# The mixer's query side on the 208 rows needed later, as plain fp32 products

**Trace summary.** One profiled execution on the slowest core, in us unless ns is written; L12 is line 12 of the kernel. 1 busy time (PEld: TensorE's weight loads), 2 busy tenths in 40 slices (PEclk: granted clock), 3 DMA queues, 4 the chain that ended last, 5 costly groups with the idle time before them and its releaser, 6 DMA issues.

```text
span 759.4 us, 12637 instructions; the slowest of 8 cores (736.8 to 759.4 us)
## 1 busy us (share of the span) xinstructions
PE 659.1 (87%) x4790; PEld 567.0 (75%) x4790; DVE 554.9 (73%) x1280; ACT 367.2 (48%) x741; POOL 127.9 (17%) x173
## 2 busy tenths in 40 slices
PE   7999999999999989799999899999998997133234
PEld 6899999988888845799999899999997764000001
DVE  3589899789899956667755988878887755747432
ACT  3664444567787626346546655545556561210001
POOL 2010030001000000000110111111000114857670
PEclk8988888888899999899999999999999999555555
DMA  8776599435453234764444799999864566999995
GB/s 228 209 209 175 166 236 274 122 79 159 109 150 105 88 110 142 208 190 135 140 148 130 226 313 306 287 300 306 282 204 130 192 230 223 270 338 323 320 319 207
DMA packets 43596, 157.31 MB, mean 207 GB/s; under 512 B 5392, under 2 KB 5872, under 8 KB 43152
## 3 DMA queue, kind: packets, MB, share of 16 engines
q1 hardware_dynamic: 26400, 95.17, 40.9%
q0 software_dynamic: 17136, 61.34, 26.6%
HBM read 155.28 MB, written 0.16 MB: 205 GB/s over the span
## 4 chain that ended last, share of the span: by engine, by line
PE 71%; POOL 8%; DMA 8%; DVE 7%; ACT 3%; issue 3%; another core or an unknown queue 1%; POOLq 0%; SPq 0%; DVEq 0%; ACTq 0%
PE bank L418 11%; PE bank L419 11%; PE bank L420 11%; PE bank L425 10%; POOL arena L1223 7%; PE bank L427 5%; DMA arena<-in_ev,arena 4%; DMA ring_raw<-in_stream 3%; PE bank L454 3%; DVE arena L1774 3%; PE bank L620 2%; DVE ring_lo L1703 1%; PE bank L632 1%; PE bank L446 1%; PE bank L649 1%
## 5 line engine op out<-in xcount | busy, mean ns | idle before, releaser
L1703 DVE TENSOR_TENSOR ring_lo<-ring_raw,ring_hi 128x1024 fp32r<-128x1024 f32 x167 | 203.1, 1222 | 75.3 <-ACT ring_hi L1234 75.1
L1234 ACT ACTIVATE ring_hi<-ring_raw 128x1024 fp32r<-128x1024 f32 (+1 forms) x179 | 177.9, 998 | 110.3 <-DMA ring_raw<-in_stream 52.3
L418 PE MATMUL bank<-operand_parts,ring_hi 128*128 128x256 f32 (+1 forms) x536 | 161.1, 301 | 1.3 <-DVE ring_lo L1703 1.3
L419 PE MATMUL bank<-operand_parts,ring_hi 128*128 128x256 f32 (+1 forms) x536 | 157.3, 293 | 0.0
L420 PE MATMUL bank<-operand_parts,ring_lo 128*128 128x256 f32 (+1 forms) x536 | 157.1, 293 | 0.0
L425 PE MATMUL bank<-operand_parts,ring_hi 128*128 128x416 f32 x416 | 127.6, 369 | 0.2 <-DVE ring_lo L1703 0.2
L418 PEld LDWEIGHTS bank<-operand_parts,ring_hi 128*128 128x128 f32 x536 | 110.9, 207 | 8.9 <-issue 7.0
L419 PEld LDWEIGHTS bank<-operand_parts,ring_hi 128*128 128x128 f32 x536 | 111.1, 207 | 0.6 <-issue 0.2
L420 PEld LDWEIGHTS bank<-operand_parts,ring_lo 128*128 128x128 f32 x536 | 110.9, 207 | 0.0
L427 PE MATMUL bank<-operand_parts,ring_lo 128*128 128x208 f32 x416 | 107.4, 258 | 0.0
L1774 DVE SCALAR_TENSOR_TENSOR arena<-arena 128x256 f32<-128x256 f32 x240 | 101.0, 480 | 1.5 <-ACT arena L1326 0.7
(11 more groups left out here) (358 smaller groups left out, 1060.7 us busy)
## 6 DMA issues: line engine op xcount, KB each, us to landing
ring_raw<-in_stream SPq DMA_DIRECT2D x179, 512.0 KB, 4.8
arena<-in_late POOLq DMA_DIRECT2D x32, 512.0 KB, 7.3
arena<-bias_rows POOLq DMA_DIRECT2D x8, 384.0 KB, 5.7
arena<-in_memT SPq DMA_DIRECT2D x2, 512.0 KB, 7.3
arena<-in_xT POOLq DMA_DIRECT2D x1, 1024.0 KB, 8.7
arena<-in_xr POOLq DMA_DIRECT2D x1, 1024.0 KB, 13.2
arena<-in_w POOLq DMA_DIRECT2D x2, 512.0 KB, 17.5
arena<-in_memT POOLq DMA_DIRECT2D x1, 1024.0 KB, 6.8
```

What stands on the lines that cost most here:

```text
L418: pe.matmul(out, wh, xh, start=start, stop=False, **kw)
L419: pe.matmul(out, wh, xl, start=False, stop=False, **kw)
L1234: act.activation(w_hi[:, slot, 0:n], raw[:, slot, 0:n], ACT.Copy).then_inc(hi_ready, 1)
L1703: dve.tensor_tensor(w_lo[:, slot, 0:n], raw[:, slot, 0:n], (raw if n == 1 else w_hi)[:, slot, 0:n].bitcast(F32), ALU.subtract)\
```

**Old kernel.**

- time, three runs: 755.01 us median (751.73 to 758.09)
- the profiled execution: span 759.4 us on core 3; the cores span 736.8 to 759.4 us
- busy, share of the span: TensorE 87%, VectorE 73%, ScalarE 48%, GpSimd 17%
- chain that ended last: TensorE 71%, GpSimd 8%, DMA 8%, VectorE 7%, ScalarE 3%
- 75 to 100 us: TensorE, VectorE, ScalarE busy; clock: 25.00, 22.72, 11.22 us; 0.81
- 225 to 250 us: the same: 25.00, 22.44, 20.46 us; 1.00
- 300 to 325 us: the same: 21.09, 16.19, 11.05 us; 0.86
- VectorE: low parts of the weights (L1703): 167 x 1.222 us = 203.1 us
- ScalarE: high parts (L1234): 179 instructions, 177.9 us
- VectorE: filter taps (L1774): 240 x 0.480 us = 101.0 us

**Computes.**

```python
def hybrid_mixer(h, ...):
    (u_conv, q, kc, vc, ks, vs, kw, vw, g_nsa_heads, g_conv, g_attn) = jnp.split(h @ w_in, SPLIT_POINTS, axis=-1)
    conv_out = conv_module(u_conv, ...)      # gate, 31-tap causal depthwise filter, layer norm, silu, v @ pw_w
    nsa_out = nsa_attention(q, kc, vc, ks, vs, kw, vw, g_nsa_heads, ...)   # 16 heads: compressed + selected + window
    y = jax.nn.sigmoid(g_conv) * conv_out + jax.nn.sigmoid(g_attn) * nsa_out
    return y @ w_out

def first_block(x, mem, ...):
    x = x + hybrid_mixer(rms_norm(x, norm_mix_g), ...)
    x = x + cross_attention(rms_norm(x, norm_x_g), mem, ...)
    x = x + swiglu(rms_norm(x, norm_ffn_g), ...)
    return rms_norm(x, final_norm_g)
```

**Patch.** The query side of the mixer (queries, gates, attention rows, the convolution behind its filter, the output projection) runs on 208 rows. Which rows those are differs by core, while the program is the same, so they are picked with 0/1 factors that each core gets as an input: ScalarE copies one choice times its mask, VectorE adds the others times theirs. This is done for the normed input (`own_x`), for the filtered convolution (`conv_own`, behind all taps) and for the mixer's sum (`mixing`, where halves change places for half of the cores). Queries, gate projections and both output projections, 41 units in all, are used raw. The output projection gives columns, so that the turn by the permutation and the statistics by rows go, and the residual `x2` comes in the new order. The position bias comes ready from the host per core instead of being made on the chip. The core's own rows are picked in the tail by `own_selected`.

```diff
-        RAW = {0, 1} | {U[name] + n for name in ("xkb", "xv", "xv1") ...}
+        RAW = {0, 1} | {U[name] + n for name in ("q", "gates", "gattn", "gconv", "xkb", "xv", "xv1", "pwout") ...}
...
             def gate_slot(n):
-                project_cols(U["gattn"] + n, 7 if n else 0, ("gate", n))
+                project_raw(U["gattn"] + n, 7 if n else 0, ("gate", n), own_x)
...
-            def rows_out(u, n, xh, xl, name, landed_bank):
+            def wout_unit(n):
+                u = pwout_unit(1, n)
+                raw_unit(u)
+                pe.wait_ge(y_ready, n + 1)
...
                 for b in range(4):
-                    m = rows_quarter(u % RING, b, xh, xl, n == 0, n == KC - 1)
+                    for k in range(2):
+                        c0 = slice((2 * b + k) * P, (2 * b + k + 1) * P)
+                        m = pe.matmul(bank[b][:, k * S:k * S + N], raw[:, u % RING, c0], mixing[:, n, :], ...)
...
-            turn_reordered()
             take(4, ("xq", 0))
             take(5, ("xq", 1))
             project_two(U["xq"], (4, 5), O_X)
-            spread(N_X)
+            norm_own_columns(N_X, "wout")
...
-            def load(u, slot, guarded):
-                if guarded:
-                    sp.wait_ge(lo_ready, u - RING + 1)
-                sp.dma_start(raw[:, slot, :], stream[u]).then_inc(landed[slot], 16)
+            def load(u):
+                before = u - RING
+                if before in RAW:
+                    sp.wait_ge(unit_done, before + 1)
+                elif before >= 0:
+                    sp.wait_ge(lo_ready, SPLITS[before])
+                sp.dma_start(raw[:, u % RING, :], stream[u]).then_inc(landed[u % RING], 16)
...
+            pool.wait_ge(conv_selected, 1)
+            pool.tensor_tensor(csum, conv_own[:, 0, :], conv_own[:, 1, :], ALU.add).then_inc(csum_seq, 1)
+            for c in range(2, KC - 2):
+                pool.wait_ge(csum_seq, c - 1)
+                pool.tensor_tensor(csum, csum, conv_own[:, c, :], ALU.add).then_inc(csum_seq, 1)
...
+            def kept(dst, source):
+                act.activation(dst[:, :, 0:192], source[:, :, 0:192], ACT.Copy, scale=side(FIRST_HALF))
+                return act.activation(dst[:, :, 192:N], source[:, :, 192 + TURN:S], ACT.Copy, scale=side(SECOND_HALF))
...
+            hi_to(U["xq"] + RING - 1)
+            summed_operand("wout", G_X)
...
+            def selected_rest(dst, source):
+                def moved(n0, n1, from_, mask):
+                    return dve.scalar_tensor_tensor(dst[:, :, n0:n1], from_, side(mask), dst[:, :, n0:n1], ALU.mult, ALU.add)
+                moved(0, HD, source[:, :, HD:P], SECOND_HALF)
+                ins = moved(REST, 192, source[:, :, P:S - 16], SECOND_HALF)
+                for r in range(4):
+                    if r:
+                        after(ins)
+                    moved(HD, REST, source[:, :, r:HD:4], EARLIER_RESIDUE + r)
+                    ins = moved(192, N, source[:, :, 192 + r::4], LATER_RESIDUE + r)
+                return ins
...
-                    some_taps(3 if u < U["kc"] and j % 2 == 0 else 6 if U["q"] + 2 <= u < U["q"] + 6 else 4)
+                if u == U["uconv"] + 6:
+                    dve.wait_ge(own_kept, 1)
+                    selected_rest(own_x, hf).then_inc(own_ready, 1)
+                elif u >= U["uconv"] + 2:
+                    some_taps(3 if u < U["kc"] and j % 2 == 0 else 5 if u in RAW else 4)
...
             some_taps(len(TAPS))
-            dve.wait_ge(csum_seq, 5)
+            for batch in range(2):
+                c = (slice(0, KC - 2), slice(KC - 2, KC))[batch]
+                dve.wait_ge(conv_kept, batch + 1)
+                ins = selected_rest(conv_own[:, c], cacc[:, c])
+                if batch == 0:
+                    ins.then_inc(conv_selected, 1)
...
+            def own_selected():
+                after(dve.tensor_scalar(own_sum, xc[:, :, 0:P:4], side(OWN_RESIDUE), None, ALU.mult))
+                for r in range(1, 4):
+                    ins = dve.scalar_tensor_tensor(own_sum, xc[:, :, r:P:4], side(OWN_RESIDUE + r), own_sum, ALU.mult, ALU.add)
...
```

More of the change, by code:

```diff
@@ L57 @@
 BATCH = 4
+QUERY_ROWS = (REST, P)
+QUERY_TILES = (slice(0, REST), slice(REST, N))
+CMP_SEEN = (7, NCMP)
+TURN = P - REST
+FIRST_HALF, SECOND_HALF, LATER_RESIDUE, EARLIER_RESIDUE, OWN_RESIDUE = 0, 1, 2, 6, 10
 STAGES = [("xk", 6), ("uconv", 16), ("kc", 2), ("vc", 2), ("q", 8), ("ks", 2), ("kw", 2), ("gates", 1), ("v", 4),
@@ L271, in build @@
         opnd_used = sem("opnd_used")
[L272 to L275, removed]
+        bias_in, bias_negated = [sem(f"bias_in{k}") for k in range(4)], sem("bias_negated")
         z_in = [sem("kc_shifted"), sem("vc_shifted")]
@@ L346, in build @@
         U = FIRST
-        (O_MEM, O_MIX, O_CONV, O_Y, O_X, O_XO, O_FFN, O_2) = range(8)
+        (O_MEM, O_MIX, O_X, O_XO, O_FFN, O_2) = range(6)
         EARLY_TAPS = 7
@@ L362, in build @@
         LAST_GATE = 1
[L363 to L367, removed]
+        RAW = {0, 1} | {U[name] + n for name in ("q", "gates", "gattn", "gconv", "xkb", "xv", "xv1", "pwout") for n in range(dict(STAGES)[name])}
+        SPLITS = list(itertools.accumulate(u not in RAW for u in range(UNITS)))
+        FIRST_USE = [U[n] for n in ("xk", "uconv", "xq", "xo", "ffn", "k2")]
+        FROM_PSUM = (O_XO,)
+        READY = [KC * (k + 1 - sum(f < k for f in FROM_PSUM)) for k in range(6)]
         (N_MIX, N_X, N_FFN) = range(3)
@@ L438, in raw_unit, with project_raw @@
                 pe.wait_ge(landed[u % RING], 16 * (u // RING + 1))
[L440 to L443, removed]
+            def project_raw(u, b, name, columns, half=None, ready=None):
+                n = columns.shape[2]
+                if half != 1:
+                    raw_unit(u)
+                    take(b, name)
+                for c in range(KC) if half is None else range(half * KC // 2, (half + 1) * KC // 2):
                     if u == 0 and c % (KC // 2) == 0:
                         pe.wait_ge(mem_in[c // (KC // 2)], 16)
-                    m = pe.matmul(bank[b][:, 0:S], raw[:, u % RING, c * P:(c + 1) * P], columns[:, c, :], start=c == 0, stop=c == KC - 1)
-                m.then_inc(unit_done, 1)
+                    if ready is not None:
+                        pe.wait_ge(ready, c + 1)
+                    m = pe.matmul(bank[b][:, 0:n], raw[:, u % RING, c * P:(c + 1) * P], columns[:, c, :], start=c == 0, stop=c == KC - 1)
+                if half != 0:
+                    m.then_inc(unit_done, 1)
             def raw_row_unit(u0, j, b):
@@ L530, in norm_columns, with norm_own_columns @@
                 m.then_inc(norm_sum, 1)
[L532 to L540, removed]
+            def norm_own_columns(k, name, b=3):
+                pe.wait_ge(col_summed, SUMMED[name])
                 take(b, ("norm", k))
@@ L593, in _ @@
                         m.then_inc(cmp_h, 1)
-            project_cols(U["gates"], 4, ("gates", "rows"))
+            project_raw(U["gates"], 4, ("gates", "rows"), own_x)
             drained(0)
@@ L629, in nsa_transposes @@
                     if hh == 0:
[L630 to L633, removed]
+                        for n in range(2, 4):
+                            pe.transpose(bank[4 + b][:, n * P:(n + 1) * P], ident[:], ident[:])
+                    n0 = SEEN_AT[b]
+                    for t, k in ((0, 0), (1, 0), (1, 1)):
+                        n = QUERY_ROWS[t]
+                        k0 = 384 * b + (t + k) * P
+                        pe.transpose(bank[4 + b][:, n0:n0 + n], prob[0:n, s, k0:k0 + P], ident[0:n, 0:n])
+                        n0 += n
+                    n = QUERY_ROWS[b]
+                    m = pe.transpose(bank[4 + b][0:NCMP, CMP_AT[b]:CMP_AT[b] + n], prob[0:n, s, 768 + b * NCMP:768 + (b + 1) * NCMP], ident[0:n, 0:n])
                 m.then_inc(probsT, 1)
@@ L670, in gate_slot @@
             def gate_slot(n):
-                project_cols(U["gattn"] + n, 7 if n else 0, ("gate", n))
+                project_raw(U["gattn"] + n, 7 if n else 0, ("gate", n), own_x)
             def gate_half(n, half):
[L674 to L682, removed]
+                project_raw(U["gattn"] + n, LAST_GATE if n == 2 * KC - 1 else 7, ("gate", n), own_x, half)
             gate_slot(0)
@@ L717, in _ @@
                 raw_row_unit(U["xv1"], j, 0)
[L719 to L724, removed]
-            def rows_out(u, n, xh, xl, name, landed_bank):
-                unit(u)
+            def wout_unit(n):
+                u = pwout_unit(1, n)
+                raw_unit(u)
+                pe.wait_ge(y_ready, n + 1)
                 if n == 0:
                     for b in range(4):
-                        take(b, (name, b))
+                        take(b, ("wout", b))
                 for b in range(4):
-                    m = rows_quarter(u % RING, b, xh, xl, n == 0, n == KC - 1)
+                    for k in range(2):
+                        c0 = slice((2 * b + k) * P, (2 * b + k + 1) * P)
```

(71 more changed lines are left out.)

375 lines of the change are left out of this document (146 added, 229 removed).

**After the run.** Change in run time: +1.2%.

The changed kernel took 762.79 us (median) against 755.01 us before: ratio 1.0121, 95% interval 1.0084 to 1.0158, so 1.2% slower where 748 us was forecast. The profiled execution of the changed kernel took 761.39 us, with core spans of 745.3 to 759.6 us. Of the experiments, e5 and e6, and e7 and e8, ran on chips whose clock was lower or whose runs spread more (the kernel before itself took 765.55 and 772.99 us there), so they have no interval and are read by their traces.

What follows compares the result with a forecast made beforehand. TensorE was taken as the bound before the cross attention, with projections level and the attention's 5 us lost at the column sum; -5.6 - 3.9 - 2.5 + 4 + 1 = -7 us gave 748 us, range 734 to 762.

Steps and rivals of the forecast that it cites:

- The input projections: Stage ahead of the compression of keys: no term in the sum; convolution-projection and output units together were called level, 5.62 against 5.63 us.
- 8 us less: Column sum to cross attention: the terms -5.6, -3.9, -2.5 and +4 us of the sum taken together.
- plain products cost as much as split ones: Projections: four plain fp32 products of 208 columns take 1.41 us plus the fill, half a split gate unit 1.62 us.
- narrower transposes and value products give about 5 us: Attention: narrower transposes and value products save about 5 us, estimated from their columns.
- this gain turns into a longer wait at the column sum: Convolution's column sum: selection and five GpSimd sums behind the taps, about 6 us, turn the attention's 5 us into waiting.
- wait of 3.9 us at the first output unit: First output-projection unit: TensorE's 3.9 us wait there goes from the path.
- 2.5 us of low clock: Behind the wait at the first output unit: about 2.5 us of halved clock goes, an estimate.
- turn by the permutation (5.63 us): Before the cross attention: turning rows by the permutation, 5.63 us, goes from the path.
- late query weights: Cross attention: raw units hold ring slots, first query weights land late, the residual's operand waits; about 4 us added.
- tail's selection adds 1 us: Tail: the selection there adds 1 us.
- The strongest way to the other side: Waits at the column sum and query weights both halve the clock behind them: 764 us; slower by over 1% got 0.12.
- both new waits: The waits at the convolution's column sum and at the cross attention's first query weights.

Runs made afterwards that it cites:

- e5: Changed kernel with bias loads spread and without VectorE's selection of the normed input: 784.94 us, kernel before 765.55 us there; profiled execution 751.65 us.
- e6: Changed kernel with bias loads spread, without VectorE's selections of the normed input and the filtered convolution: 777.65 us, kernel before 765.55 us there.
- e7: Changed kernel, bias loads at once, without VectorE's selection of the normed input: 776.90 us, kernel before 772.99 us there.
- e8: Changed kernel, bias loads at once, without VectorE's selections of the normed input and the filtered convolution: 774.29 us, kernel before 772.99 us there.

**Why the prediction was wrong.**

The prediction was 748 us, range 734 to 762; the kernel took 762.79 us, 1.2% slower than before. The main cause is that the change put new work at places where VectorE and the weight stream were already behind, and TensorE waited for it, while the removed weight splits had not been on TensorE's path. Two stretches make the difference to the forecast. The input projections, for which the sum had no term, became 8.2 us longer by the mean of the cores. And from the convolution's column sum to the cross attention, where the sum had put 8 us less, the mean of the cores fell by only 1.1 us. The largest single new cost, VectorE's selection of the filtered convolution between the last filter tap and the column sum, was foreseen and only mis-sized: without it the kernel took 755.96 us, level with before (ratio 0.9989, 0.9949 to 1.0029), and the wait there fell from 11.3 to 5.6 us.

- **That TensorE bounds the kernel and that plain products cost as much as split ones: right.** A query unit took 2.81 us as plain fp32 on 208 columns and 2.88 us split on 256 columns. The 50 us less of low parts on VectorE and the 46 us less of high parts on ScalarE could not shorten a stage in which TensorE set the time; what they gave elsewhere was not measured by itself. With bias loads spread and the selection of the normed input left out, the input projections came out 2.1 us shorter than before by the mean of the cores (128.0 against 130.1 us).
- **That narrower transposes and value products give about 5 us: right, nearly in size.** From the first scores to the last values the attention took 94.0 instead of 102.4 us. Of these 8.4 us, 2.6 are not the narrower products: the kernel before, with nothing but its bias loads issued early, took 99.8 us there. That leaves 5.8 us, an estimate by difference.
- **That this gain turns into a longer wait at the column sum: right, and mis-sized on both sides.** The selection and the sums were put at 6 us; the way from the last values to the column sum grew by 8.2 us (17.7 to 25.9), the wait from 3.0 to 11.3 us. VectorE's selection takes 7.7 us; GpSimd's sums run beside it and add nothing, against what the prediction said of them. That 8.2 us lost met 8.4 us gained, so that this term came out at nothing as forecast, is in part luck.
- **The input projections: the step that failed.** The sum has no term for them, and no reason is given for that. They became 11.1 us longer on one core and 9.3 us on another, 8.2 us by the mean, more than the whole forecast gain. Two parts of the change made it. The position bias, 3.1 MB, was loaded in one burst, and a weight unit took 15.2 us to land; with the loads spread, the kernel took 758.5 us (ratio 1.0062), and the kernel before with nothing but its own bias loads put together took 759.11 us (ratio 1.0068). And the selection of the normed input, 5.04 us of VectorE, stood where VectorE frees the banks for TensorE; with the loads spread and this selection left out too, the compression began at 125.0 instead of 133.2 us on one core and 6.4 us earlier by the mean, in traces from two chips and without a timed comparison. In this stretch each of the eight cores waited 4.9 to 8.4 us in the changed kernel, 3.3 to 5.0 us with the loads spread, 0 to 1.4 us with both parts away, and 0 to 1.0 us before the change. The prediction counted 41 weight splits less on ScalarE and VectorE, but here the low parts of the weights were still being made, with VectorE busy 47.9 of 50 us before the change.
- **That the wait of 3.9 us at the first output unit goes, and 2.5 us of low clock with it: overrated.** The wait went. But on the eight cores of that execution it had been 1.0 to 3.9 us, and 3.9 was the longest. The clock rows of the page belonged to a core that had run at a clock of 0.81 from 50 to 200 us, where another had 1.00.
- **That the turn by the permutation (5.63 us) goes and about 4 us come back through late query weights: right in kind, low in size.** From the last output product to the first cross attention scores it took 15.9 us before and 15.2 to 16.6 us after, so that the removed turn brought about nothing. TensorE of core 4 waits 1.8 us ahead of the last output unit, 2.0 us for the residual's operand and 2.1 us in the query units, 5.9 us in all, and the clock fell behind the second: products took 0.39 instead of 0.20 us from 348.1 to 351.4 us. On another core the waits were 1.8, 1.2 and 1.7 us and the clock stayed. The trace leads from the first two waits back to ScalarE standing for the query weights, 8.84 and 2.30 us. That these are late because raw units hold their ring slots is argued from the order of loads (the third query unit's load is issued when the last but one output unit is done, at 340.09 us, and lands at 344.90 us); the one experiment on this stretch moved an instruction of ScalarE and changed nothing (ratio 1.0117). It was not isolated.
- **That the tail's selection adds 1 us: right in size.** From the second block's own projections to the expert query it grew by 1.4 us on one core and 1.1 us on the other. TensorE's wait behind the selection itself was 0.4 us.
- **The strongest way to the other side** was put at 764 us by the clock falling behind both new waits. The time came out there, but mostly by another way. Behind the column sum the stretch to the variance sum took 9.6 us after and 10.3 us before, so the longer wait cost no further clock there; behind the wait for the residual's operand the clock fell on one core and not on another. It also fell behind the waits in the input projections.

What stays open: the sum of the parts. Loads spread and both selections left out gave spans of 729.0 to 742.3 us on cores 0 to 5, where the changed kernel had 749.5 to 759.6 us, but no timed comparison confirmed it; with both selections left out and the loads at once, on a chip where the kernel before took 772.99 us, it took 774.29 us. What a later start of raw units' next loads costs ahead of the cross attention stays open too.

**What to carry to other kernels.**

Work taken from an engine is worth something only in the stage where that engine set the time; look stage by stage at who waits for whom, and ask the same of work that comes in: 5 us at a place where the engine is late can cost more than 50 us saved elsewhere give. When loads are merged or moved, check what else is in flight at that moment: here 3 MB at once delayed a weight stream that a shallow ring keeps only four units ahead, though the same early loads took 2.6 us out of a later stage. Read a wait on several cores before it goes into a sum, for cores of one execution can differ by 3 us in one wait and by 20% in clock.

**What the runs showed of the hardware that was not expected.**

- From its issue one weight unit of 512 KB took 15.2 us to land beside four loads of 768 KB from another queue (15.5 us beside eight of 384 KB, on the same core); the median of the kernel's units is 4.7 us.
- With the bias loads spread, a wait of only 3.3 us was followed by products of 0.21 us instead of 0.12 us, the lower of the clock's two levels, 1.2 instead of 2.4 GHz; the windows' mean clock from 60 to 80 us was 0.91 with it and 1.00 without.
- The selection's ten VectorE operations took 5.04 us for 2,432 elements a partition, while a weight split of 1,024 elements takes 1.22 us in one: the eight small ones of 128 elements took 0.44 us each. The two large ones, of 512 and 896 elements, took 0.75 and 1.15 us, which by their difference makes 0.13 us for 128 elements, an estimate; the other 0.3 us do not grow with the size, and no run separates what they are (the small ones read every fourth element and most wait for one before).
